# Seven-product multiplication for the output projection and the conv mixer's gated pair, with idle matmuls at two places

### What does this kernel compute?

```python
h = rms_norm(x, attn_norm); proj = h @ w_in
h_c, b_g, c_g = proj[..., 0:512], proj[..., 512:1024], proj[..., 1024:1536]
y_a = (b_g * causal_conv3(c_g * h_c)) @ w_out_conv
merged = g_a * y_a + g_b * y_b + g_c * y_c      # three sigmoid gates, three mixers
x = x + merged @ w_o                            # 1024 x 1024
h2 = rms_norm(x, ffn_norm)                      # router reads h2
x = x + hierarchical_moe(h2, ...)               # 32 experts, 3 MB of weights each
```

### What does the change do?

Both products take the Strassen-Winograd form: the quarters of the left matrix and of the right matrix are combined by additions, and seven products replace eight.

- `w_o` is split in halves of 512 columns (h), each computed by seven products of 128 tokens x 256 columns x 512 rows. GpSimd makes four weight differences per half, VectorE four sums of the merged activations. VectorE adds each product straight to the blocks of `xs` that need it. The order of turned and routed blocks is `BLOCKS`.
- hc and cg, side by side, are one product with 1024 columns, token-major; the two are multiplied there and the result is transposed (`uT`), since the convolution wants channels on partitions.
- Idle matmuls (`keep_awake`) are added after the first input tile's transposes and before the down products of a layer's last group of experts.

```diff
-WO_ORDER = (0, 2, 1, 3, 4, 5, 6, 7)
+BLOCKS = ((0, 0), (0, 2), (0, 1), (1, 1), (1, 0), (0, 3), (1, 3), (1, 2))
...
-        for name in ("vs", "lat", "qs", "ks", "hc", "bg", "cg"):
+        for name in ("vs", "lat", "qs", "ks"):
             units += [(name, l, h) for h in range(2)]
-        units += [("gs", l, 0), ("gx", l, 0), ("gb", l, 0), ("gq", l, 0)]
+        units += [("gs", l, 0), ("gx", l, 0)]
+        units += [("hc", l, 0), ("cg", l, 0), ("cg", l, 1), ("hc", l, 1), ("bg", l, 0), ("bg", l, 1)]
+        units += [("gb", l, 0), ("gq", l, 0)]
...
     if name == "wo":
-        return ("wo", l, 2 * i + 1)
+        return ("wo", l, i // 2, (5, 6)[i % 2])
...
+                def pair_sum(n, dst, x, y):
+                    for c in range(HC):
+                        cols = slice(512 * c, 512 * (c + 1))
+                        last = nc.gpsimd.tensor_tensor(dst[:, cols], x[:, cols], y[:, cols], ALU.subtract)
+                    last.then_inc(pair_weight_sums, 1)
+                    pool.wait_ge(pair_weight_sums, 4 * l + n)
...
+                wait_unit(pool, "wo", l, 0)
+                projection_sum(1, b12, b12, b11)
+                wait_unit(pool, "wo", l, 1)
+                projection_sum(2, wo_t2[0], b22, b12)
+                wait_unit(pool, "wo", l, 2)
+                projection_sum(3, r12, r12, r11)
+                wait_unit(pool, "wo", l, 3)
+                wait_pe(pool, "wo", l, 0, 0)
+                projection_sum(4, b11, wo_t2[0], b11)
+                wait_pe(pool, "wo", l, 0, 1)
+                projection_sum(5, b21, wo_t2[0], b21)
+                pool.wait_ge(y_used, 4 * split_at[(l, 1)] + 4)
+                projection_sum(6, wo_t2[1], r22, r12)
+                wait_pe(pool, "wo", l, 1, 0)
+                projection_sum(7, r11, wo_t2[1], r11)
+                wait_pe(pool, "wo", l, 1, 1)
+                projection_sum(8, r21, wo_t2[1], r21)
...
+            def projection(l, h, k):
+                ps = begin("wo", l, h, k)
+                b11, b12, b21, b22 = wo_weights(l, h)
+                a11, a12, a22 = mT[:, 0:HC, 0:P], mT[:, HC:DC, 0:P], mT[:, HC:DC, P:T]
+                left = (a11, a12, wo_left[:, 0], wo_left[:, 1], wo_left[:, 3], wo_left[:, 2], a22)[k]
+                right = (b11, b21, b12, wo_t2[h], b22, b11, b21)[k]
...
+                onto = k in (3, 4, 5)
+                for c in range(HC):
+                    mm = pe.matmul(ps[:, 0:WB], left[:, c, :], right[:, c, :], start=c == 0 and not onto, stop=c == HC - 1,
+                                   skip_group_check=True)
...
+            def pair_product(l, k):
+                ps = begin("g", l, k)
...
+                for c in range(HC):
+                    mm = pe.matmul(ps[:, :], left[:, c, :], right[:, c, :], start=c == 0 and not onto, stop=c == HC - 1,
+                                   skip_group_check=True)
...
+                        if t == 0:
+                            keep_awake(bank[7], AWAKE_LAST)
...
-                for name in ("hc", "bg", "cg"):
-                    for j in range(2):
-                        blocks(name, l, name, 0, (name, l, j), j)
+                for k in Y_ORDER:
+                    pair_product(l, k)
+                for j in range(2):
+                    blocks("bg", l, "bg", 0, ("bg", l, j), j)
+                for t in range(TT):
+                    pe.wait_ge(pair_ready, TT * l + t + 1)
+                    ps = begin("uT", l, t)
+                    for c in range(CB):
+                        mm = pe.transpose(ps[:, c * P:(c + 1) * P], pair_rows[2 * t][:, c * P:(c + 1) * P], ident[:])
+                    mm.then_inc(pe_done, 1)
...
+                projection(l, 0, 0)
+                projection(l, 0, 1)
+                turn_merged(l, 2)
+                projection(l, 1, 0)
+                turn_merged(l, 3)
+                projection(l, 1, 1)
+                projection(l, 0, 2)
+                turn_block(l, 0, 0)
+                projection(l, 0, 3)
+                pe.wait_ge(wr_ready, l + 1)
+                route_block(l, 0, 0)
...
+                projection(l, 1, 6)
+                turn_block(l, 0, 3)
+                projection(l, 1, 5)
+                route_block(l, 0, 3)
+                wait_read(pe, "wo", l, 0, 4)
+                keep_awake(B("wo", l, 0, 4), AWAKE_TILE)
+                turn_block(l, 1, 3)
+                turn_block(l, 1, 2)
+                keep_awake(B("wo", l, 0, 4), AWAKE_TILE)
+                route_block(l, 1, 3)
+                route_block(l, 1, 2)
...
+                        keep_awake(begin("down", l, pr, 0), AWAKE_FIRST)
                         down_part(0)
                         down_part(1)
...
+                pair_copy(1, 0)
                 act.wait_ge(z_abs, l + 1)
                 act.activation(l0[:, :, :], l0[:, :, :], ACT.Exp)
                 link(act.activation(l1[:, :, :], l1[:, :, :], ACT.Exp))
+                pair_copy(2, 2)
                 act.activation(l0[:, :, :], l0[:, :, :], ACT.Ln, bias=1.0)
                 act.activation(l1[:, :, :], l1[:, :, :], ACT.Ln, bias=1.0).then_inc(z_sp, 1)
-                copy_pair("hc", l, hc)
+                pair_copy(4, 1)
+                pair_copy(6, 3, -1.0)
                 copy_pair("bg", l, bg)
...
+                def residual(h, k):
+                    wait_pe(dve, "wo", l, h, k)
+                    ps = B("wo", l, h, k)[:, 0:WB]
+                    for t, n in {0: ((0, 0),), 1: ((0, 0),), 2: ((1, 1),), 3: ((0, 1),), 4: ((0, 1),), 6: ((1, 0),), 5: ((1, 1), (1, 0))}[k]:
+                        m = xs[:, t, 512 * h + WB * n:512 * h + WB * (n + 1)]
+                        ins = dve.tensor_tensor(m, m, ps, ALU.subtract if k == 6 else ALU.add)
...
+                def projection_sums():
...
+                    wait_read(dve, "mT", l, 2)
+                    wait_pe(dve, "mT", l, 3)
+                    dve.tensor_tensor(wo_left[:, 0], a21, a22, ALU.add).then_inc(wo_sums, 1)
+                    done(dve.tensor_tensor(wo_left[:, 2], a11, a21, ALU.subtract), "mT", l, 3)
+                    dve.wait_ge(wo_sums, 3 * l + 1)
+                    dve.tensor_tensor(wo_left[:, 1], wo_left[:, 0], a11, ALU.subtract).then_inc(wo_sums, 1)
```

More of the change, by code:

```diff
@@ L194, in make_plan @@
             p.add(("z", l, j), "act")
-        for name, by in (("hc", "act"), ("bg", "act"), ("cg", "dve"), ("latT", "dve")):
+        for k in Y_ORDER:
+            by = "dve" if k in (0, 3, 5) else "act"
+            if k in (3, 5, 4):
+                p.place(("g", l, k), by, p.jobs[("g", l, {3: 0, 5: 0, 4: 2}[k])][1])
+            else:
+                p.add(("g", l, k), by)
+        for name, by in (("bg", "act"), ("uT", "act"), ("latT", "dve")):
             for j in range(2):
@@ L227, in make_plan @@
         p.place(("mT", l, 1), "act", 4)
[L228 to L237, removed]
+        p.place(("wo", l, 0, 0), "dve", 0)
+        p.place(("wo", l, 0, 1), "dve", 1)
+        p.place(("mT", l, 2), "act", 5)
+        p.place(("wo", l, 1, 0), "dve", 2)
+        p.place(("mT", l, 3), "dve", 4)
+        p.place(("wo", l, 1, 1), "dve", 6)
+        p.place(("wo", l, 0, 2), "dve", 1)
+        p.place(("tr2", l, 0, 0), "dve", 3)
+        p.place(("wo", l, 0, 3), "dve", 0)
+        p.place(("tr2", l, 0, 2), "dve", 3)
+        p.place(("wo", l, 0, 4), "dve", 1)
+        p.place(("wo", l, 0, 6), "dve", 7)
+        p.place(("tr2", l, 0, 1), "dve", 3)
+        p.place(("wo", l, 0, 5), "dve", 0)
+        p.place(("wo", l, 1, 2), "dve", 6)
+        p.place(("tr2", l, 1, 1), "dve", 3)
+        p.place(("wo", l, 1, 3), "dve", 2)
+        p.place(("tr2", l, 1, 0), "dve", 3)
+        p.place(("wo", l, 1, 4), "dve", 6)
+        p.place(("wo", l, 1, 6), "dve", 5)
+        p.place(("tr2", l, 0, 3), "dve", 3)
+        p.place(("wo", l, 1, 5), "dve", 2)
+        p.place(("route", l, 0), "dve", 4)
+        p.place(("tr2", l, 1, 3), "dve", 3)
+        p.place(("tr2", l, 1, 2), "dve", 0)
         p.place(("route", l, 1), "dve", 7)
@@ L694, in y_quarters, with wo_weights @@
             return [src[:, 2 * k:2 * k + 2, t * P:(t + 1) * P] for t in range(2) for k in range(2)]
+        wo_left = area[:, lat_at + 576:lat_at + 576 + 2048].rearrange("p (i c n) -> p i c n", i=4, c=HC)
+        wo_t2 = [area[:, a0:a0 + 1024].rearrange("p (c n) -> p c n", c=HC) for a0 in (3 * CB * T + H * T, 3 * CB * T + 1024)]
+        def wo_weights(l, h):
+            return [half_unit("wo", l, 2 * h + k)[:, :, WB * n:WB * (n + 1)] for k in range(2) for n in range(2)]
+        pair_rows = [area[:, a0:a0 + 512] for a0 in (mark + 2 * CB * T, mark, mark + 2 * CB * T + 512, mark + 512)]
         def work_rows(l):
@@ L794, in _ @@
                 elif name == "wo":
-                    dst, src = block_unit(name, l, i), w_o[l, :, WB * i:WB * (i + 1)].rearrange("(c p) n -> p c n", p=P)
+                    h, k = i // 2, i % 2
+                    dst = half_unit("wo", l, i)
```

(154 more changed lines are left out.)

42 lines of the change are left out of this document (28 added, 14 removed).

### What did one profiled run look like?

The page is one execution under the profiler, slowest core; times in us unless marked ns, Lnnn a source line. Parts: engine busy times, 40 slices in busy tenths (PEclk is TensorE's granted clock), DMA queues, the critical chain, the costliest instruction groups (busy, mean ns, idle before and its releaser), DMA issues.

```text
span 991.2 us, 14070 instructions
## 1 busy us (share of the span) xinstructions
PE 919.1 (93%) x5720; PEld 559.9 (56%) x5720; DVE 363.5 (37%) x696; ACT 231.0 (23%) x534; POOL 244.2 (25%) x224
## 2 busy tenths in 40 slices
PE   8999999999997998997999999999999989987885
PEld 5788645454874543544557885464548645444442
DVE  2415535673344121321140436367642342211013
ACT  3132042523231111111120501325232311111012
POOL 0221186697000000000001403866950000000000
PEclk9999999999999998798999999999999999999898
DMA  8963355467759999999999342545686799999995
GB/s 282 350 230 110 113 169 170 147 248 284 296 215 370 422 425 421 425 421 423 364 288 392 138 138 85 180 161 169 255 308 246 268 414 423 423 422 424 422 416 205
DMA packets 90000, 288.88 MB, mean 291 GB/s; under 512 B 17744, under 2 KB 32080, under 8 KB 68048
## 3 DMA queue, kind: packets, MB, share of 16 engines
q1 hardware_dynamic: 89936, 287.97, 76.0%
HBM read 286.90 MB, written 1.05 MB: 291 GB/s over the span
## 4 chain that ended last, share of the span: by engine, by line
PE 75%; DMA 10%; DVE 6%; SPq 5%; issue 1%; POOL 1%; ACT 1%; DVEq 0%; POOLq 0%; ACTq 0%
PE bank L984 14%; PE bank L1060 13%; DMA ring<-in_w_exp_down 7%; PE bank L1116 6%; PE bank L1094 6%; PE bank L1019 6%; PE bank L1000 5%; PE bank L1448 4%; PE bank L1144 4%; PE bank L1133 4%; DMA area<-in_w_exp_down 3%; SPq L817 3%; SPq L812 2%; DVE area L2270 1%; POOL ring L865 1%
## 5 line engine op out<-in xcount | busy, mean ns | idle before, releaser
L913 POOL TENSOR_TENSOR ring<-ring 128x512 f32<-128x512 f32 x96 | 129.1, 1377 | 167.6 <-PE bank L1060 101.4
L984 PE MATMUL bank<-hT,ring 128*128 128x256 f32 x640 | 139.0, 379 | 0.0
L984 PEld LDWEIGHTS bank<-hT,ring 128*128 128x128 f32 x640 | 121.4, 190 | 17.2 <-issue 0.6
L1116 PE MATMUL bank<-ring,area 128*32 128x256 f32 x1376 | 116.2, 390 | 7.8 <-DMA ring<-in_w_exp_up 7.7
L950 POOL TENSOR_TENSOR rope_t<-area 128x128 f32<-128x128 f32 x32 | 12.2, 401 | 397.2 <-PE bank L1473 300.5
L1060 PE MATMUL bank<-ring 128*128 128x512 f32 x192 | 83.8, 594 | 0.0
L1116 PEld LDWEIGHTS bank<-ring,area 128*32 128x32 f32 x1376 | 56.6, 111 | 36.8 <-issue 12.4
L1133 PE MATMUL bank<-ring,area 128*32 128x512 f32 (+1 forms) x356 | 59.7, 625 | 17.0 <-DMA area<-in_w_exp_down 8.5
L1116 PE MATMUL bank<-area 128*32 128x256 f32 x512 | 68.9, 385 | 2.6 <-ACT area L1719 2.5
L1448 PEld LDWEIGHTS bank<-area 128*128 128x128 f32 x512 | 62.5, 200 | 10.5 <-issue 10.5
L1144 PE MATMUL bank<-area 128*128 128x512 f32 (+1 forms) x136 | 63.0, 601 | 5.7 <-DVE area L2281 5.7
(11 more groups left out here) (319 smaller groups left out, 1199.5 us busy)
## 6 DMA issues: line engine op xcount, KB each, us to landing
ring<-in_w_in SPq DMA_DIRECT2D x47, 1024.0 KB, 7.4
ring<-in_w_exp_up SPq DMA_DIRECT2D x44, 1024.0 KB, 17.0
ring<-in_w_exp_gate SPq DMA_DIRECT2D x38, 1024.0 KB, 20.1
ring<-in_w_exp_down SPq DMA_DIRECT2D x35, 1024.0 KB, 19.8
area<-in_w_exp_gate SPq DMA_DIRECT2D x19, 1024.0 KB, 12.5
area<-in_w_exp_down SPq DMA_DIRECT2D x14, 1024.0 KB, 25.6
ring<-in_w_o SPq DMA_DIRECT2D x8, 1024.0 KB, 5.2
area<-in_w_exp_up SPq DMA_DIRECT2D x7, 1024.0 KB, 21.0
```

The source lines that it names most:

```text
L913: last = nc.gpsimd.tensor_tensor(dst[:, cols], x[:, cols], y[:, cols], ALU.subtract)
L984: mm = pe.matmul(ps[:, b * T:(b + 1) * T], w[c // HC][:, c % HC, c0:c0 + P], hT[:, c, :], start=c == 0, stop=c == DC - 1)
L1116: mm = pe.matmul(ps[mine, 0:FE], xe[:, c, mine], in_unit(name, l, QE * pr + e)[:, c, :], start=c == 0, stop=c == DC - 1, skip_group_check= ...
```

### How long did it take before?

| what | value |
|---|---|
| time, median of 3 | 991.33 us (991.1 to 991.61) |
| the profiled execution's own time, its span | 992.92 us, 991.2 us |
| TensorE (PE) busy | 919.1 us, 93% |
| VectorE, ScalarE, GpSimd busy | 363.5, 231.0, 244.2 us |
| mean granted TensorE clock | 0.973 of full speed |
| DMA, 50 us of experts (400 to 450 us) | 422 GB/s |
| DMA, 275 to 300 us (end of the mixers of layer 0) | 240 GB/s |
| chain that ended last | PE 75%, DMA 10%, DVE 6%, SPq 5% |

### What did the forecast say?

TensorE was taken to bound both changed places, DMA the expert stretch. From 991.3 us, 8.2 us for two layers and 1.8 us for idle matmuls were subtracted, giving 981.3; forecast 981.5 us, range 976.5 to 987.

### Did it help?

| | before | after |
|---|---|---|
| median | 991.47 us (991.05 to 994.19, 6 runs) | 999.76 us (998.28 to 1000.7, 6 runs) |
| the profiled execution's own time, its span | 992.92 us, 991.2 us | 999.43 us, 997.7 us |
| VectorE, GpSimd busy | 363.5, 244.2 us | 410.9, 337.0 us |
| PE busy | 919.1 us | 917.9 us |

What follows compares the result with a forecast made beforehand.

Steps and rivals of the forecast that it cites:

- So 27.8 - 24.0 - 2.0 = 1.8 us less per layer.: Projection stretch: hc and cg matmuls 27.8 us, replaced by seven products at 24.0 us plus added transposes at 2.0 us.
- GpSimd's four weight differences (5.3 us each) and ScalarE's copies have slack there, since bg's 13.9 us of matmuls still lie between the products and the transposes.: Projection stretch: GpSimd's differences and ScalarE's copies were claimed to have slack, covered by bg's 13.9 us of TensorE matmuls.
- Net 2.3 us per layer: Output projection: 56 matmuls instead of 64 save 3.5 us, about 1.2 us given back, leaving 2.3 us per layer.
- eight matmuls fewer at 3.5 us: Output projection: 64 matmuls become 56, 16 instructions fewer, claimed 3.5 us less per layer.
- given back, not 1.2: Output projection: wait for first sums behind the last turned block, and two blocks to turn and route at the end, 1.2 us.
- an earlier start moves it all: Expert stretch, DMA-bound: the queue has room before experts release slots, so earlier starts carry through; 2 x 4.1 = 8.2 us.
- Idle matmuls, 1.8 us.: Kernel start and end: idle matmuls avoid TensorE's low clock, 1.2 us at the start and 0.6 us at the end.
- The way to slower: Held w_o pieces delay expert transfers, TensorE waits for GpSimd's eight differences; 3 us per layer beyond the saving, 996 us; slower 0.06.

### Why the prediction of 981.5 us was wrong, and the kernel got slower

The kernel took 999.76 us, 0.75% more than before (interval 0.61 to 0.88%), where 981.5 us were forecast. The main cause is one wait per layer in the seven products that now make hc and cg. The fourth product issued accumulates onto the first one's bank and waits 4.9 us for VectorE to read it, and behind it TensorE's granted clock is 0.59 for 4.2 us in layer 0 and 0.50 for 4.4 us in layer 1, worth another 2.0 and 2.8 us. (The size belongs to the execution and not to the layer: with only the output projection's weight differences shortened the wait stayed, and the same two figures were 2.7 and 2.0 us.) VectorE is late because the small instructions ahead of that read run beside two weight differences of GpSimd: the last four of them take 1.25 to 1.38 us each instead of 0.28 to 0.35. Moving only the read ahead of these four gave 985.73 us; making only GpSimd's differences later, with VectorE's order kept, gave 987.92 us. Either alone turns the change into a gain over the kernel before (0.6 and 0.4%).

In the profiled executions the stretch with the seven products, from the attention scores to the gates, lost 9.15 us over both layers, where 3.6 us less were forecast. The output projection's stage gave 1.05 us, where 4.6 us were forecast. These two make up 16.3 of the 18.3 us between forecast and measurement.

Point by point:

- *"So 27.8 - 24.0 - 2.0 = 1.8 us less per layer."* The sum subtracts what TensorE no longer computes and adds eight transposes at 2.0 us. The matmul terms are right, and the last one was too large: a transpose is one instruction, not two, so the eight cost 0.87 us. With VectorE's read moved up, and the wait gone, the stretch from the scores to the gates fell from 52.06 to 49.68 us, 2.4 us. But as changed it rose to 56.25 and 57.02 us.
- *"GpSimd's four weight differences (5.3 us each) and ScalarE's copies have slack there, since bg's 13.9 us of matmuls still lie between the products and the transposes."* This is the step that failed. It looked at who must be ready for the transposes at the end and not at the banks inside the seven products, where the fourth needs VectorE's read of the first, 10.5 us after the first began. It also priced GpSimd's work only by whether it finishes in time, and not by what it does to VectorE meanwhile. With hc, bg and cg projected as before and the rest of the change kept, the kernel took 990.18 us, 9.6 us less: all of the loss came in here.
- *"Net 2.3 us per layer"* for the output projection. The mechanism, eight matmuls fewer at 3.5 us, is there, and the term was mis-sized: from the last branch product to the router's stage it was 0.53 us less in both layers. So 3 us are given back, not 1.2: GpSimd's differences overlap VectorE's sums of the last branch, which take 1.65 to 1.75 us instead of 0.69. With these differences cut to one column in 256 the stage is 33.91 us instead of 37.76, so they cost 3.85 us. Layer 1 also loses 1.1 us ahead of it (gates to projection 132.64 us, 131.50 before), 0.9 us of it one gap of TensorE behind the last branch's gate products for which the profile names no releaser:

```profile
736.36 5.39 PE L1215 MATMUL bank<-ring,area 128*128 128x512 f32 x12 [0.90 <-issue]
```

The gap is absent where hc and cg are projected as before (131.50 us again) and stays where GpSimd's differences are made later (132.65 us). So it comes with the seven products of hc and cg; its cause stays open.
- *"an earlier start moves it all"*: right, with the sign turned. The claim was that time won before the experts is won for the whole kernel, as the queue has room there. From layer 0's router to layer 1's scores the kernel took 268.15 us, 268.44 before; the last transfers began 7.4 us later and the span ended 6.5 us later. The transfers never gave the loss back.
- *Idle matmuls, 1.8 us.* Not shown. Without them the changed kernel took 1000.11 us; its ratio to before, 1.0092, has an interval of 1.006 to 1.0124, which holds the changed kernel's 1.0075 and is too wide to exclude 1.8 us. In that run's profile both places took their shorter times without them (13.90 us for the first 32 instructions, 1.07 us for the 16 at the end).
- *The way to slower* that was named, weight pieces of the output projection held too long, is not what happened: the projection's stage did not get longer. Its other half, GpSimd's work delaying TensorE, is near the cause, but the delay goes through VectorE and through the pair.

The Trainium skill, "SBUF — State Buffer", section "SBUF: two separate sides", says that VectorE and GpSimd share one pair of ports, held for the whole of an instruction, and that a VectorE instruction takes part when it runs in a two-port mode, or when it has two SBUF inputs and the GpSimd instruction reads SBUF. The trace agrees for two inputs: sums of two SBUF tensors went from 0.69 to 1.65 us beside GpSimd, and the addition that reads a bank took 0.67 us. The single-source scalings went from 0.28 to 1.29 us; by the rule they would be in a two-port mode, which no row shows.

What stays open: what both repairs give together, and whether the output projection can keep its 3.5 us with GpSimd's differences made at another time; neither was tried.

### What carries over to other kernels?

When products accumulate onto each other's banks, every read between two of them is a deadline for the reading engine: write down when that engine's queue reaches it, with the durations its instructions have beside the new work, not with those they had alone. New work on GpSimd is priced twice, once by its own end and once by what VectorE executes in those microseconds; small VectorE instructions suffer most, as most of those slowed took about 1 us longer, whatever their size. Here each wait of 4.9 us of TensorE cost 6.9 to 7.7 us with the lower clock behind it, and the stretch of the experts behind it, bound by transfers, passed the loss on.

### What did the runs show of the hardware?

- Beside GpSimd's 128x512 subtractions (1.24 us each alone), most of VectorE's fp32 instructions on SBUF took about 1 us longer, whatever their size: two on 4 columns 2.35 us instead of 0.36, one on 128 columns 1.29 us instead of 0.28, one on 512 columns with two SBUF inputs 1.65 us instead of 0.69. An addition with one operand in a bank did not: 0.67 us in the changed kernel, 0.69 us where GpSimd was idle.
- GpSimd is slowed as well: four of its subtractions took 4.97 us with VectorE idle (1.24 us each), eight took 10.93 us beside small VectorE instructions (1.37 us each), and four took 8.4 us beside VectorE instructions of 1024 and 2048 columns (2.1 us each).
- After 4.9 us without work, TensorE had a granted clock of 0.59 over the next 4.2 us in layer 0 and then the full clock; in layer 1 it was 0.50 over 4.4 us and 0.97 over the 12.1 us behind. A wait of 1.44 us at the same place left it at 1.00.
- An fp32 matmul is two instructions, an fp32 transpose through TensorE one: eight transposes of 128x128 add 0.87 us to the chain.
